# The scan's chunk matrices as products of 64x64 quarters, without the block-diagonal copies of a and r

## The edit

`byhead`, its memsets and its four transfers for each unit are left out. A chunk matrix is now made head by head: the stationary operand is a 64x64 piece of k or b (channels of head h, tokens of chunk c), the moving one is a and r of that head and chunk, 128 columns. Each pair of banks now holds one operand's matrices, a bank for each head with both directions side by side (before, a bank for each direction with both heads). Both banks of k are written ahead of the wait for `t4`, both banks of b behind it, with one semaphore step for each operand. VectorE's masks keep their number and size and read a head's two directions.

```diff
--- before.py
+++ after.py
@@ -83,7 +83,6 @@
         sem = lambda name: ctx.enter_context(nc.semaphore(name))
         dirs, slots = range(2), range(2)
         opt = [[sb(f"opt{s}{d}", [P, 4, P]) for d in dirs] for s in slots]
-        byhead = [[sb(f"byhead{s}{d}", [P, 4, P]) for d in dirs] for s in slots]
         vc = [[sb(f"vc{s}{d}", [P, P]) for d in dirs] for s in slots]
         ended = [[sb(f"ended{s}{d}", [P, 2]) for d in dirs] for s in slots]
 
@@ -124,7 +123,7 @@
         rest_act, rest_dve, rest_pe = sem("rest_act"), sem("rest_dve"), sem("rest_pe")
         SA = Steps("ta0 tv0 b00 b01 ta1 tv1 b10 b11")
         SV = Steps("kj0 kj1 bj0 bj1 e0")
-        SP = Steps("tm0 tm1 kj0 kj1 bj0 bj1")
+        SP = Steps("tm0 tm1 kj bj")
         FA = Steps("d1 e1 d2 e2 d3 z1 t3 xv z2 t4")
         FV = Steps("d0 n1 n2 x1 x2 x3 x4 x5")
         FP = Steps("dt d1 e1 d2 e2 x1 d3 x2 x3 z1 t3 x4 xv z2 t4 x5")
@@ -134,6 +133,7 @@
         by_unit = lambda ps, d: ps[:, d * 2 * P:(d + 1) * 2 * P].rearrange("p (h k e) -> p h k e", h=2, k=2)
         quad = lambda ps: ps[:].rearrange("p (u n) -> p u n", u=4)
         blocks = lambda ps: ps[:, 0:4 * CHUNK].rearrange("p (u n) -> p u n", u=4)
+        by_dir = lambda ps: ps[:, 0:4 * CHUNK].rearrange("p (d k n) -> p d k n", d=2, k=2)
         of_chunk = [slice(c * CHUNK, (c + 1) * CHUNK) for c in range(2)]
         four = lambda m: m.unsqueeze(1).to_broadcast([P, 4, m.shape[-1]])
         block = ctx.enter_context(nc.Block())
@@ -164,10 +164,6 @@
                             tok = bass.ds(t0[d], P)
                             src = row(ops[d], chan, P)[:, :, tok]
                             sp.dma_start(opt[s][d][:], src).then_inc(loaded[s], 16)
-                            for h in range(2):
-                                rows = slice(h * HEAD, (h + 1) * HEAD)
-                                sp.dma_start(byhead[s][d][rows, 2 * h:2 * h + 2, :],
-                                             row(ops[d, h * HEAD:], chan, HEAD)[:, 0:2, tok]).then_inc(loaded[s], 16)
                             sp.dma_start(vc[s][d][:], row(vals, chan, P)[:, tok]).then_inc(loaded[s], 16)
                             sp.dma_start(ended[s][d][:],
                                          row(end_decay[d], chan, P)[:, bass.ds(ch0[d], 2)]).then_inc(loaded[s], 16)
@@ -181,9 +177,6 @@
                 pool.tensor_copy(near[c], k.near[c, :, c])
                 pool.tensor_copy(ident[c], k.ident[c, c]).then_inc(masks_made, 1)
             pool.wait_ge(masks_made, 2)
-            for s in slots:
-                for d in dirs:
-                    pool.memset(byhead[s][d][:], 0.0)
             for d in dirs:
                 for c in range(2):
                     last = pool.memset(rt[d][c][:], 0.0)
@@ -195,14 +188,14 @@
 
             def front(s, i, nth):
 
-                pool.wait_ge(loaded[s], nth * 160 + 160)
+                pool.wait_ge(loaded[s], nth * 96 + 96)
                 pool.sem_inc(passed, 1)
                 for d in dirs:
                     pool.tensor_copy(r_kept[s][:, d, :], opt[s][d][:, 1, :])
                     last = pool.tensor_copy(end_kept[s][:, d, :], ended[s][d][:])
                 last.then_inc(kept, 1)
                 pool.wait_ge(kept, i + 1)
-                pool.wait_ge(start_pe, SP("bj1", i))
+                pool.wait_ge(start_pe, SP("bj", i))
                 pool.sem_inc(slot_free[s], 1)
                 pool.wait_ge(start_dve, SV("e0", i))
                 pool.tensor_tensor(X0[:], E0[:], four(ident[:]), ALU.add).then_inc(x0_made, 1)
@@ -318,9 +311,10 @@
             def chunk_matrix(at, s, i):
                 line = Line(dve, start_dve, SV, i)
                 line.at = at
-                nm, t, n, d = (("kj0", kj, 6, 0), ("kj1", kj, 4, 1), ("bj0", bj, 2, 0), ("bj1", bj, 7, 1))[at]
-                dve.wait_ge(start_pe, SP(nm, i))
-                line(nm, masked(t[s][:, d, :, :], blocks(pb[n]), causal[:, d, :, :]))
+                nm, t, n = (("kj0", kj, 6), ("kj1", kj, 4), ("bj0", bj, 2), ("bj1", bj, 7))[at]
+                of_head = slice(2 * (at % 2), 2 * (at % 2) + 2)
+                dve.wait_ge(start_pe, SP(nm[:2], i))
+                line(nm, masked(t[s][:, :, of_head, :], by_dir(pb[n]), causal[:, :, of_head, :]))
                 if nm == "bj1":
                     e_all = bj[s][:].rearrange("p d (h k) i -> p d h k i", k=2)[:, :, :, 0, :]
                     line("e0", masked(E0[:].rearrange("p (d h) i -> p d h i", d=2), e_all,
@@ -428,10 +422,13 @@
                     last = nc.tensor.transpose(pb[7 - 2 * d][:, n * P:(n + 1) * P], src, k.ident[:])
                 sp(last)
 
-            def chunk_matrix(at, s):
-                ps, n, d = ((6, 3, 0), (4, 3, 1), (2, 2, 0), (7, 2, 1))[at]
-                for c in of_chunk:
-                    last = mm(blocks(pb[ps])[c], opt[s][d][:, n, c], byhead[s][d][:, :, c])
+            def chunk_matrices(n, banks, s):
+                passed()
+                for d in dirs:
+                    for c in of_chunk:
+                        for h, ps in enumerate(banks):
+                            last = mm(by_dir(pb[ps])[c, d, :, :], opt[s][d][of_chunk[h], n, c],
+                                      opt[s][d][of_chunk[h], 0:2, c])
                 sp(last)
 
             def body(s, i, front, rest, more):
@@ -524,7 +521,7 @@
                     fp(each(1, of(N1), of(X3)))
                     fp(turned(3, of(X3)))
                 if more:
-                    pe.wait_ge(loaded[1 - s], nth(1 - s, i + 1) * 160 + 160)
+                    pe.wait_ge(loaded[1 - s], nth(1 - s, i + 1) * 96 + 96)
                     transposes(0, 1 - s)
                 if front:
                     fa("t3")
@@ -540,24 +537,21 @@
                     fp(each(2, of(N2), of(X4)))
                     fp(turned(0, of(X4)))
                 if more:
-                    chunk_matrix(0, 1 - s)
+                    chunk_matrices(3, (6, 4), 1 - s)
                 if front:
                     fa("t4")
                     fp(each(1, of(T4), of(Z2)))
                 if more:
-                    chunk_matrix(1, 1 - s)
-                    chunk_matrix(2, 1 - s)
                     pe.wait_ge(start_act, SA("b01", i + 1))
-                    chunk_matrix(3, 1 - s)
+                    chunk_matrices(2, (2, 7), 1 - s)
 
             def start(s, i):
-                pe.wait_ge(loaded[s], 160)
+                pe.wait_ge(loaded[s], 96)
                 for d in dirs:
                     transposes(d, s)
-                for at in range(3):
-                    chunk_matrix(at, s)
+                chunk_matrices(3, (6, 4), s)
                 pe.wait_ge(start_act, SA("b01", i))
-                chunk_matrix(3, s)
+                chunk_matrices(2, (2, 7), s)
 
             pe.wait_ge(zeroed, 1)
             pe.wait_ge(cleared, 2)
```

## The program it belongs to

```python
def step(S, inp):
    r_t, w_t, k_t, v_t, a_t, b_t = inp
    sa = jnp.einsum('dbhvk,dbhk->dbhv', S, a_t)
    S = S * w_t[..., None, :] + sa[..., None] * b_t[..., None, :] + v_t[..., None] * k_t[..., None, :]
    y = jnp.einsum('dbhvk,dbhk->dbhv', S, r_t)
    return S, y

S0 = jnp.zeros((2, B, H, N, N), jnp.float32)
_, ys = lax.scan(step, S0, xs)
```

## Where the time went without the edit

| | |
|---|---|
| time, median of 3 runs | 3371.9 us (3370.13 to 3376.21) |
| profiled execution, its own time and its span | 3371.77 us, 3370.3 us |
| TensorE matmul busy, whole span | 3034.6 us (90%) |
| TensorE matmul busy from 450 to 1070 us (scan) | 601.25 of 620 us, granted clock 1.00 |
| VectorE busy there | 276.10 us |
| ScalarE busy there | 250.38 us |
| GpSimd busy there | 115.89 us |
| share of the DMA engines there | 0.34, 101 GB/s |

### Profiler output for the unedited kernel

How to read it: one execution, slowest core, us unless ns; L and a number is a source line. 1 busy time by engine, 2 the same in 40 slices (tenths; PEclk the granted TensorE clock), 3 DMA queues, 4 the chain that set the end, 5 groups by cost and what they waited for, 6 DMA issues and landing times. The chain is left out here.

```text
span 3370.3 us, 63467 instructions
## 1 busy us (share of the span) xinstructions
PE 3034.6 (90%) x23034; PEld 2132.6 (63%) x23035; DVE 1906.5 (57%) x2699; ACT 1325.7 (39%) x1853; POOL 449.9 (13%) x606
## 2 busy tenths in 40 slices
PE   6999979999999688593999999999989999999968
PEld 4877758888887565482454554554546666666646
DVE  4578634444444477684464654554656666666665
ACT  3343334434443477451433332334334444444421
POOL 2324111111211000012010000100100000000030
PEclk8999989999999799796999999999999999999989
DMA  4233423333333210355677576576778999999964
GB/s 163 66 126 115 187 86 117 112 105 100 101 103 138 93 45 7 115 136 138 224 252 255 213 255 216 198 261 226 253 256 289 334 336 337 335 337 336 336 262 144
DMA packets 388520, 649.57 MB, mean 193 GB/s; under 512 B 44140, under 2 KB 140088, under 8 KB 387384
## 3 DMA queue, kind: packets, MB, share of 16 engines
q1 hardware_dynamic: 341480, 531.80, 45.3%
q10 hardware_dynamic: 21536, 65.02, 5.6%
q0 software_dynamic: 25424, 51.70, 4.8%
HBM read 539.05 MB, written 109.33 MB: 192 GB/s over the span
## 5 line engine op out<-in xcount | busy, mean ns | idle before, releaser
L1655 DVE TENSOR_TENSOR wrest<-wslot,whigh 128x2048 fp32r<-128x2048 f32 x264 | 586.7, 2283 | 10.7 <-ACT whigh L1572 10.0
L1572 ACT CAST whigh<-wslot 128x2048 fp32r<-128x2048 f32 x264 | 483.7, 1900 | 1.4 <-issue 1.4
L1874 PE MATMUL hc<-wslot,aTt 128*128 128x512 f32 x1024 | 455.9, 598 | 0.0
L1874 PEld LDWEIGHTS hc<-wslot,aTt 128*128 128x128 f32 x1024 | 186.8, 190 | 233.1 <-issue 212.6
L1822 PE MATMUL hc<-whigh,xparts 128*128 128x512 f32 x544 | 223.7, 411 | 0.0
L270 ACT COPY N<-pb 128x256 f32<-128x256 f32 x288 | 107.3, 373 | 278.1 <-PE pb L401 258.4
L1823 PE MATMUL hc<-wrest,xparts 128*128 128x512 f32 x544 | 216.5, 398 | 0.0
L1824 PE MATMUL hc<-whigh,xparts 128*128 128x512 f32 x544 | 216.3, 398 | 0.0
L1576 ACT ACTIVATE sig<-glu 128x512 f32<-128x512 f32 (+1 forms) x80 | 50.6, 632 | 400.4 <-DVE glu L1667 340.7
L1830 PE MATMUL hc<-whigh,xparts 128*128 128x512 f32 x480 | 196.3, 409 | 0.0
L1831 PE MATMUL hc<-whigh,xparts 128*128 128x512 f32 x480 | 190.2, 396 | 0.0
(11 more groups left out here) (416 smaller groups left out, 5940.8 us busy)
## 6 DMA issues: line engine op xcount, KB each, us to landing
wslot<-in_w SPq DMA_DIRECT2D x192, 2048.0 KB
expert_out<-zeros ACTq DMA_DIRECT2D x15, 2048.0 KB, 7.6
scan_ops<-res SPq DMA_DIRECT2D x8, 2048.0 KB, 9.6
opt<-scan_ops SPq DMA_DIRECT2D x64, 256.0 KB, 3.2
expert_out<-yo ACTq DMA_DIRECT2D x64, 256.0 KB, 7.2
win<-in_w_in SPq DMA_DIRECT2D x27, 512.0 KB, 4.1
byhead<-scan_ops SPq DMA_DIRECT2D x128, 64.0 KB, 2.8
wslot<-in_w_ple_gate SPq DMA_DIRECT2D x4, 2048.0 KB
```

The source lines that it names most:

```text
L1572: nc.scalar.copy(part_of(w_high[c], h), part_of(w[c], h)).then_inc(high_made, 1)
L1655: nc.vector.tensor_tensor(part_of(w_rest[c], h), part_of(w[c], h), part_of(w_high[c], h), ALU.subtract).then_inc(rest_made, 1)
L1874: return nc.tensor.matmul(hc[c][:], aT[:, q, :], w[c][:, q, :], start=False, stop=(q == ND - 1))
```

## On the chip

Change in run time: -0.78%.

The changed kernel takes 3345.24 us (median of 4 runs, 3342.98 to 3345.79) against 3371.04 us (4 runs): 25.8 us less, ratio 0.9922 with a 95% interval of 0.991 to 0.9935. The forecast was 3344 us. The profiled execution took 3345.79 us, its span is 3344.3 us.

What follows compares the result with a forecast made beforehand. TensorE was taken to set the scan's pace, nearly without a gap through 32 units of 20 us. 0.75 us for 31 units (23 us) plus 5 us at the start made 28 us less: 3344 us, range 3333 to 3362 us.

Steps and rivals of the forecast that it cites:

- a shorter stream of matmuls between two units: Scan, between units: eight 64x64 products take 0.45 us, not 0.85; the next unit's first product follows about 0.8 us sooner.
- The steps around it: Scan, around the b products: k neither wins nor loses, VectorE's b masks come slightly sooner, the later gating product moves along.
- The k quarters: Scan, ahead of x5's product: eight 64x64 products still fit before ScalarE's copies finish, so nothing is won or lost.
- VectorE's two masks for b: Scan, VectorE, 0.42 us each: they can come only some 0.2 us sooner, as VectorE becomes the nearer limit.
- The product `pb<-bk,ua`: Scan, TensorE, waiting for ScalarE's copies: the real gate of what follows, to move by most of 0.8 us.
- The rate of the quarters: Scan, TensorE: 64x64 products sharing columns overlap, four at once, so eight take 0.45 us, in place of 0.85.
- The rival: Scan, TensorE: products sharing columns run serially, eight take 1.07 us, 3377 us in all; slower by over 0.2%: chance 0.09.
- The size of the gain for a unit: Scan, each unit: 0.75 us taken for 31 units, 23 us.
- VectorE's sum behind x5: Scan, end of a unit: the sum ends at 705.15 and the next unit's first product can follow about 0.8 us sooner.
- The start: Start of the scan: the memsets (1.92 us) and four transfers' issue (1.48 us for two) go, 5 us in all.

## Afterwards

### Why the prediction was right, and where a step missed

The length of a unit below is the time between two of GpSimd's additions to the tile `mt`, one for each unit, as the mean of two neighbours. A quarter is a product with a 64x64 stationary operand. x5 is the last of a unit's sums on VectorE; TensorE's product for it is the last of the unit. The scan is timed from VectorE's first memset in it.

- **Main cause: a shorter stream of matmuls between two units, until VectorE is the limit.** I had said that eight 64x64 quarters take 0.45 us in place of 0.85, and that this lets the next unit's first product go earlier. It did: from the last product of a unit to the first of the next it took 2.06 us before and 1.40 to 1.49 us after, the unit went from 20.15 to 19.52 us, and 31 times 0.62 us are 19 of the 25.8 us. With the old 128x64 products in the new order the unit was 20.07 us and the kernel took 3371.36 us; with the old products and no copies, memsets or transfers at all it was 20.14 us; with the new products and all the memsets and transfers put back it was 19.52 us. That leaves the products, with the split of the banks by head and the fewer semaphore steps that came with them, which were not varied alone. Of the products themselves, the smaller amount that streams and the missing change of form (about 0.2 us, below) were not told apart.
- **The steps around it held.** The k quarters were to win and lose nothing: from the product ahead of them to x5's product it took 1.22 us before and 1.22 after. VectorE's two masks for b were to come some 0.2 us sooner: behind the start of x5's product they came after 1.73 us instead of 1.86. The product `pb<-bk,ua`, which waits for ScalarE's copies behind the next unit's first product, was to move along: it follows 2.04 us behind that product before, 2.04 to 2.09 after.
- **The rate of the quarters.** I had read from the attention scores that row groups which share columns overlap, and took 0.45 us for eight quarters. With the b products issued twice, eight more cost 0.44 us. Putting one head's products ahead of the other's made sixteen of them 0.47 us dearer and the unit 19.89 us long, not 19.61 (the kernel 3354.18 us, ratio 0.9959, against 3349.37 us, 0.9933; these two intervals overlap a little). The rival, that such quarters run one after the other and the time is 3377 us, fell.
- **The size of the gain for a unit, a term that was mis-sized.** I had 0.75 us, measured are 0.62. VectorE's sum behind x5 was to let the next product go almost as soon as it ends; in the trace the product starts 0.26 and 0.35 us behind the sum's end, 1.40 and 1.49 us behind the start of x5's product, and the profile puts up to 0.38 us of TensorE's idle time there down to that sum. With the b products issued twice, 0.35 of the added 0.44 us were hidden there, so the stream had become shorter than the path over VectorE. The units gave 19 us, not 23.
- **The start, the term that missed most.** I had counted 5 us for the memsets and four transfers as won. The first chunk product did come 4.2 us earlier against the scan's own start (12.3 us behind VectorE's first memset, not 16.5). But in the profiled run the granted clock then stayed at 0.50 (1.2 GHz) until about 456 us, where before it was 1.00 (2.4 GHz) from 443 on, and the first addition of `mt` came 40.3 us behind that memset, against 39.7 before: by then nothing was left. By the second addition it was 2.5 us (62.5 against 65.0). In the kernel before with neither copies nor their memsets and transfers it was 4.3 us there (60.7). So the start gave nothing to 4 us, by where the clock rose. On that moment the Trainium skill (TensorE: Matmul & The Clock Gate, Part 1) says that it is "run-variable", depending on where the activity monitor stands when the kernel begins. The traces agree that it varies: with the same code at the scan's start as the changed kernel, the clock rose 22 us behind TensorE's first instruction there in the changed kernel, and 12 and 13 us behind it in the two kernels that issue b twice. Spare products on TensorE ahead of the scan brought the clock up early, but it fell again during the first unit; the scan became 3.7 us shorter up to the last addition of `mt`, and the part from there to the end, whose code is the same, 4.4 us longer, so the total stayed at 3344.5 us.
- **So 3344 us was met partly by luck.** I had counted 23 us for the units and 5 for the start. The profiled runs are 26.0 us apart: 19 us are the units, 0.5 us were lost up to the first addition of `mt` and 0.8 us ahead of the scan, and some 8 us came from elsewhere. About 3 lie in three intervals at the ends of the scan's loop, the first two and the last: 25.27, 21.00 and 20.42 us before, 22.26, 20.66 and 19.01 us after, 4.8 us less where three steady units account for 1.9. The first of them holds a stop of TensorE, 3.19 us before with a low clock behind it, 2.41 us after with none. Another 3 lie in the tail of the scan: from the last addition of `mt` to the last output 8.6 us (1072.0 to 1080.6) against 11.4 (1093.1 to 1104.5), where the clock before was 0.63 and 0.61 from 1096 us on, and 1.00 after. Another 2 lie behind the scan, in code that was not changed (2263.7 us from there to the end, against 2265.8). Nothing ties these last 5 us to the change: with the new products, those for b issued twice, tail and rest took 11.1 and 2265.8 us, nearly as in the kernel before, and over the seven profiled kernels whose output is the reference's they took 8.6 to 11.4 and 2261.5 to 2268.1 us. With the transfers kept, the ratio was 0.9946 (0.9929 to 0.9964), which is what the units alone give, 1 - 19.2 / 3371 = 0.9943.

### What to carry to other kernels

Where a block-diagonal copy lets one product serve two heads, half of its stream is zeros: products of the single blocks, ordered so that neighbours lie in different quarters of the array, took half the time in fp32 and needed no copy. Before counting such a saving, look for the next wait in that place: here VectorE's sum ended it at 0.62 us, though some 0.8 us of products (three matrices of about 0.42 us each down to 0.44 us in all) and a gap of 0.2 us had been taken from between two units. A head start of a few microseconds ahead of a stage that begins at the low clock may be lost: here 4.2 us were gone by the first unit's `mt`. And when a total disagrees with the stage that was changed, time the unchanged part too: here it varied by over 6 us from kernel to kernel.

### What the runs showed of the hardware that was not expected

- **A gap at a change of form.** Before, the first 128x64 product starts 0.56 us behind the start of a series of eight 64x64 products (702.79 to 703.35), and 0.61 us behind x5's (704.01 to 704.62). As a 64x64 product it starts 0.36 us (714.17 to 714.53) and 0.37 us (715.39 to 715.76) behind, overlapping the series. So each change from 64x64 to 128x64 cost about 0.2 us. The Trainium skill (TensorEngine Tiling (Array Packing), Key Properties) says that a change of tiling mode drains the engine; the trace fits that.
- **The clock can stay low through a busy start, and fall in one.** In the changed kernel it was 0.50 from 439 to 455 us with TensorE busy for 13.4 of 16 us. With spare products ahead of the scan it fell from 1.00 to 0.50 within the first unit, behind waits of 0.72 and 1.16 us.
- **A stop of about 3 us in the scan's first pass or its last.** At one place TensorE stops for nothing that the profile shows, in the kernel before (first line) and in the changed one (second):

```profile
468.61 0.32 PE L401 MATMUL pb<-X,N 64*64 64x64 f32 x2 [3.19 <-issue]
```

```profile
467.88 0.81 PE L395 MATMUL pb<-N 64*64 64x64 f32 x19 [2.41 <-issue]
```

Every trace has such a stop. In the three kernels with b issued twice or with spare products ahead it comes in the last pass (2.21 to 2.74 us, at 1049 to 1061 us), and the last interval of the loop is then 21.3 to 23.3 us instead of 19.0; the old products in the new order have one in each. The granted clock, 1.00 ahead of each, was 0.50 to 0.67 on the mean of the next 4 us behind the seven stops of 2.71 to 3.74 us, and stayed at 1.00 behind those of 2.21 and 2.41 us. What the stop is stays open. It moved total times by microseconds without a link to what was tried; unit lengths from the middle of the loop are free of it.
